# Evicting each expert's result in one ScalarE pass over two PSUM banks

## The chip, the cores and the metric

The kernel runs on one core of a Trainium2 chip. The metric is device time in microseconds. The kernel before takes 1219.69 us, the median of three runs (1216.21 to 1219.79).

## The reference

A two-layer decoder trunk over 512 tokens of width 1024, in float32. Each layer has a mixer (layer 0: a convolution module beside stick-breaking attention; layer 1: a gated position mixer), cross-attention into 256 memory tokens, and a mixture of experts, each with a norm ahead and a residual behind; a final norm ends it. The change touches only the mixture of experts. What that computes:

```
g   = top-1 of 4 groups ; e1, e2 = top-2 of the 4 experts in g       (per token)
h_e = silu(t @ w_gate[e]) * (t @ w_up[e])        w_gate, w_up: 1024 x 256
y   = sum over e in {e1, e2} of gate_e * (h_e @ w_down[e])     w_down: 256 x 1024
```

There are 16 experts in each layer, so 512 tokens give 1024 rows of results.

## The kernel before

Each expert is one block of 128 token slots. The tokens of a block are gathered from DRAM by an indirect DMA (`gather`, line 558), and the result of the block, 128 rows of 1024, is sent back by another (`scatter`, lines 563 to 569), row by row to its place in `ys_dram`. Slots without a token are skipped. When all blocks are scattered, `y_back` is loaded and added to the residual with the gates.

The matrix products are made in a split form: every operand is a rounded part (`_hi`) and a rest (`_lo`), and a product is three matmuls. So every megabyte of weights (a "granule") goes through the same steps. SyncE loads it into one of six slots of a ring, `raw` (line 378 for gate and up, line 381 for down), as soon as TensorE has used the granule that held the slot. ScalarE rounds it (`hi_part`, line 1169) into one of three slots of `w_hi`. VectorE subtracts (`lo_part`, line 1539), and the rest takes the place of the raw weights, `w_lo`. TensorE uses both. A block needs three granules: half of the inner dimension of gate and up, the other half, and down. The last few granules of a layer have places of their own outside the ring and are loaded ahead of the loop.

All engines run the blocks in an order that is written out by hand and pipelined over two blocks. In block b TensorE does the first half of gate and up of expert b (line 1010), the two transposes of the hidden rows of b-1 (line 1017), the eight transposes of the gathered rows of b+1 (line 997), the second half of gate and up of b, and the down product of b-1 (line 1032). `down` has 12 matmuls and leaves 1024 columns in two PSUM banks, 5 and 6. It waits for `w_lo` of its granule, for `hid_lo` of its block (line 1936) and for the eviction of the result before.

ScalarE does in block b: `hid_hi` of b-1 (line 1399), `xs_hi` of b+1 (line 1394), `hi_part` of the next block's first granule, the silu (line 1419), `hi_part` of the next block's second granule, then `y_left` of b-1 (line 1404), which copies bank 5 into the left half of `y_sb`, and after it `hi_part` of the down granule of b. VectorE does: `hid_lo` (line 1936), `xs_lo` (line 1930), `lo_part`, the product of silu and up (line 1954), `lo_part`, then `y_right` of b-1 (line 1942), which copies bank 6 into the right half, and after it `lo_part` of the down granule of b. Both engines work strictly in order.

`y_sb` has two buffers, chosen by the parity of the block. Ahead of `y_left` and `y_right` stands, from the second pair of blocks on, a wait for a scatter:

```
if not first_pair:
    act.wait_ge(*have(f"y_stored{l}_{e}", 16 * i))
y_left(1 - e, entry(l, 3 * e + 1, i)[0])
```

With b = 2i + e, the eviction writes buffer 1 - e, of block b-1; the wait counts scatters out of buffer e, and 16 i of them means that block b-2 has been scattered. The block that used buffer 1 - e last is b-3.

GpSimd issues for each block the gather of b+2, once the transposes of b have been done, and then the scatter of b-2, once both its halves have been evicted.

Of the kernel before, what the change touches and what calls it, by code (L numbers as in the profile page):

```python
# [21 lines left out]
def trunk_program(nc, x, mem, mem_norm_g, norm_mix, norm_xa, norm_ffn, final_norm_g,  # L22
# [8 lines left out]
    _, T, D = x.shape  # L31
# [3 lines left out]
    BANK = 512  # L35
# [39 lines left out]
    for name, n in (("a_even", TT // 2), ("a_odd", TT // 2), ("logits_out", 1), ("logits_t", 1), ("assigned", 1),  # L75
                    ("combined", 2 * TT), ("xs_hi", NE),
                    ("hidden", NE), ("hidden_hi", NE), ("hidden_lo", NE), ("hidden_t_in_psum", NE),
                    ("hots", 2), ("logits", TT),
                    ("overflow_known", 1), ("r_exp", 2), ("r_args", 2), ("ranks", 1),
                    ("silu", NE), ("table", 1), ("table_ready", 1),  # L80
                    ("x_exp", TT * XH), ("x_heads_hi", KD), ("x_heads_in_psum", XH), ("x_heads_lo", KD),
                    ("x_max", XH), ("x_probs", XH), ("x_probs_t", XH), ("x_probs_t_in_psum", XH), ("x_scores", XH),
                    ("xq_ready", 2), ("xs_cleared", 1), ("xs_t_in_psum", NE), ("xs_lo", NE),
                    ("xn_gained", TT), ("y_left", NE),
                    ("y_right", NE), ("kx_ready", 2), ("vx_ready", 2), ("mem_t_in_psum", MT),
                    ("mem_split_hi", KD), ("mem_split_lo", KD), ("h_xa", TT), ("h_ffn", TT), ("h_part_xa", TT),
                    ("h_part_ffn", TT), ("tile_xa", TT - 1), ("tile_ffn", TT - 1)):
        family(name, [(f"{name}{l}", n) for l in range(NL)])
# [403 lines left out]
    def _(pool):  # L492
# [44 lines left out]
        def moe(l):  # L537
            pool.dma_start(gain_b[:], norm_ffn[l:l + 1, :].to_broadcast([P, D])).then_inc(sem(f"gain_loaded{l}"), 16)
            if l == 0:

                pool.wait_ge(*have("x_heads_in_psum0", XH))
                pool.dma_start(mem_tok[:], mem[0].rearrange("(i p) d -> p i d", p=P)
                               ).then_inc(sem("mem_loaded1"), 16)

            pool.wait_ge(*have(f"h_ffn{l}", 1))
            nc.gpsimd.memset(xs[:], 0.0).then_inc(sem(f"xs_cleared{l}"), 1)

            for i in range(TT):
# [13 lines left out]

            def scatter(b):
                pool.wait_ge(*have(f"y_left{l}", b + 1))
                pool.wait_ge(*have(f"y_right{l}", b + 1))
                pool.indirect_dma_start(out=ys_dram[l], in_=y_sb[:, b % 2, :], in_offset=None,  # L566
                                        out_offset=bass.IndirectOffsetOnAxis(ap=dst_i[:, b:b + 1], axis=0),
                                        bounds_check=last_result, oob_is_err=False
                                        ).then_inc(sem(f"y_stored{l}_{b % 2}"), 16)

            gather(0)
            gather(1)
            for b in range(NE):
                if b + 2 < NE:
                    pool.wait_ge(*have(f"xs_t_in_psum{l}", b + 1))
                    gather(b + 2)
                if b >= 2:
                    scatter(b - 2)
            scatter(NE - 2)
            scatter(NE - 1)  # L580
            if l == NL - 1:
                pool.dma_start(fg_b[:], final_norm_g.rearrange("(o d) -> o d", o=1).to_broadcast([P, D])
                               ).then_inc(sem("final_gain_loaded"), 16)
            for s in range(2):
                pool.wait_ge(*have(f"y_stored{l}_{s}", 16 * (NE // 2)))

            pool.wait_ge(*have(f"overflow_known{l}", 1))
            n_over = pool.value_load(nov_i[0:1, 0:1])
            with pool.If(n_over > 0):
                for j in range(OVERFLOW):  # L590
                    pool.wait_ge(*have(f"over_index{l}", 2 * j + 2))
                    e = pool.value_load(own_i[0:1, j:j + 1], min_val=0, max_val=NE - 1)
                    for part in range(3):
                        load_expert(pool, l, e, part, over_w[part][:], sem(f"over_w{l}"))
                    pool.indirect_dma_start(out=xs[:, 0, :], out_offset=None, in_=xn_dram[l],
                                            in_offset=bass.IndirectOffsetOnAxis(ap=idx_c[:, 0:1], axis=0),
                                            bounds_check=last_row, oob_is_err=False
                                            ).then_inc(sem(f"over_x{l}"), 16)
                    pool.wait_ge(*have(f"over_y{l}", 2 * j + 2))
                    pool.indirect_dma_start(out=ys_dram[l], in_=y_sb[:, 0, :], in_offset=None,  # L600
                                            out_offset=bass.IndirectOffsetOnAxis(ap=dst_c[:, 0:1], axis=0),
                                            bounds_check=last_result, oob_is_err=False
                                            ).then_inc(sem(f"over_stored{l}"), 16)
                    pool.wait_ge(*have(f"over_stored{l}", 16 * j + 16))
# [23 lines left out]
    def _(pe):  # L628
# [300 lines left out]
        def experts(l):  # L929
# [90 lines left out]
            def down(e, b, granule_at, first_block):  # L1020
# [1 line left out]
                pe.wait_ge(*have("w_lo_ready", n + 1))  # L1022
                pe.wait_ge(*have(f"hidden_lo{l}", b + 1))
                if not first_block:
                    pe.wait_ge(*have(f"y_left{l}", b))
                    pe.wait_ge(*have(f"y_right{l}", b))
                w = w_hi[:, hs, :], lo_at(slot)
                for half in range(2):
                    for c in range(2):
# [45 lines left out]
                mem_values(1, 1, 2)  # L1075
                pe.wait_ge(*have("vx_ready1", 2))

            pe.wait_ge(*have(f"y_left{l}", NE))
            pe.wait_ge(*have(f"y_right{l}", NE))
            pe.wait_ge(*have(f"overflow_known{l}", 1))  # L1080
            n_over = pe.value_load(nov_i[0:1, 0:1])
            with pe.If(n_over > 0):
# [63 lines left out]
    def _(act):  # L1146
# [209 lines left out]
        def experts(l):  # L1356
# [42 lines left out]
                A(hid_hi[:, e].rearrange("p c n -> p (c n)"), ps[:, 4, 0:2 * P], ACT.Copy  # L1399
                  ).then_inc(sem(f"hidden_hi{l}"), 1)  # L1400

            def y_left(e, n):
                act.wait_ge(*have("w_used", n + 1))
                A(y_sb[:, e, 0:BANK], ps[:, 5, :], ACT.Copy).then_inc(sem(f"y_left{l}"), 1)

            def block_of(i, e, first_pair, last_pair):

                b = 2 * i + e
                last_block = last_pair and e == 1
# [10 lines left out]
                if not last_block:  # L1420
                    hi_part(*entry(l, 3 * e + 3, i))
                if not (first_pair and e == 0):
                    if not first_pair:
                        act.wait_ge(*have(f"y_stored{l}_{e}", 16 * i))
                    y_left(1 - e, entry(l, 3 * e + 1, i)[0])
                if not last_block:
                    hi_part(*entry(l, 3 * e + 4, i))

# [2 lines left out]
            rows_hi(0)  # L1431
            for e in range(2):
                block_of(0, e, True, False)
            with act.Fori(1, MORE) as i:
                for e in range(2):
                    block_of(i, e, False, False)
            for i in range(MORE, NE // 2):
# [3 lines left out]
            n_prep[0] += 3 * NE - 2  # L1441
            if l == 0:
                prep(first["vx1_more"] + 1)
            y_left(1, first[f"moe{l}"] + 3 * NE - 1)
            if l == 0:
                prep(first["c_v"] + 1)
                mem_values_out(1, 1, 2)
# [67 lines left out]
    def _(dve):  # L1515
# [393 lines left out]
        def experts(l):  # L1909
# [27 lines left out]
                                hid_hi[:, e].rearrange("p c n -> p (c n)").bitcast(fp32), ALU.subtract  # L1937
                                ).then_inc(sem(f"hidden_lo{l}"), 1)

            def y_right(e, n):  # L1940
                dve.wait_ge(*have("w_used", n + 1))
                V.tensor_copy(y_sb[:, e, BANK:], ps[:, 6, :]).then_inc(sem(f"y_right{l}"), 1)  # L1942

            def block_of(i, e, first_pair, last_pair):

                b = 2 * i + e
                last_block = last_pair and e == 1
# [9 lines left out]
                                ).then_inc(sem(f"hidden{l}"), 1)  # L1957
                if not last_block:
                    lo_part(*entry(l, 3 * e + 3, i))
                if not (first_pair and e == 0):  # L1960
                    if not first_pair:
                        dve.wait_ge(*have(f"y_stored{l}_{e}", 16 * i))
                    y_right(1 - e, entry(l, 3 * e + 1, i)[0])
                if not last_block:

                    lo_part(*entry(l, 3 * e + 4, i))
# [1 line left out]
            rows_lo(0, 0)  # L1968
            for e in range(2):
                block_of(0, e, True, False)  # L1970
            with dve.Fori(1, MORE) as i:
                for e in range(2):
                    block_of(i, e, False, False)
            for i in range(MORE, NE // 2):
# [3 lines left out]
            n_prep[0] += 3 * NE - 2  # L1978
            if l == 0:
                prep(first["vx1_more"] + 1)  # L1980
            y_right(1, first[f"moe{l}"] + 3 * NE - 1)
            if l == 0:
                prep(first["vx1_more"] + 2)

# [144 lines left out]
```

## Time and profile before

| | us |
|---|---|
| median of three runs | 1219.69 |
| the profiled execution | 1227.29 |
| its span | 1225.7 |
| TensorE busy | 1124.7 |
| VectorE busy | 784.0 |
| ScalarE busy | 547.3 |

The mean granted TensorE clock of the span is 0.972 of full speed. The blocks of experts run from about 510 to 681 us in layer 0 and from about 1028 to 1192 us in layer 1. Busy time of a matmul overlaps with that of the next, so TensorE's work is better read from the times between starts.

### The profile page before, as it was taken

The page shows a single profiled execution, that of the slowest core. Times are in us where ns is not written, and L with a number is a line of the kernel's source. Part 1 is how long each engine was busy: PE and PEld are TensorE (multiplying, and loading weights), DVE is VectorE, ACT ScalarE, POOL GpSimd, SP SyncE. Part 2 cuts the span into 40 slices and gives each one's busy share as a digit, 9 for nine tenths or more (in the row PEclk, how much of TensorE's full clock was granted, in tenths as well). Part 3 has the DMA queues.
Part 4 walks back from the last instruction along what each step waited for, and adds up shares of the span by engine and source line. Part 5 has one row for each costly group of instructions (what it writes and reads, how often), then busy time and mean ns, then how long its engine had stood idle before and what let it go on. Part 6 is the DMA issues. An engine that isn't in the chain of part 4 may idle for free. (4 is left out here: it accounts for less than half of the span.)

```text
span 1225.7 us, 13864 instructions
## 1 busy us (share of the span) xinstructions
PE 1124.7 (92%) x5384; PEld 906.1 (74%) x5384; DVE 784.0 (64%) x874; ACT 547.3 (45%) x587; POOL 144.8 (12%) x120
## 2 busy tenths in 40 slices
PE   6999998999999999998989899999999999999880
PEld 5888885668786788787777678878775877877760
DVE  6279996573624447598979653652544256988975
ACT  5212435443323434477767443232325132876762
POOL 0200000000000000123331100030000011333320
PEclk9999998999999999999999999999999999999995
DMA  8323351002231236689997543312220545999605
GB/s 312 119 79 101 114 196 34 1 1 69 69 103 34 70 109 227 240 320 363 336 331 286 216 181 103 103 53 102 69 103 26 189 160 184 346 369 362 247 33 228
DMA packets 69637, 201.85 MB, mean 165 GB/s; under 512 B 9520, under 2 KB 9776, under 8 KB 65488
## 3 DMA queue, kind: packets, MB, share of 16 engines
q1 hardware_dynamic: 57392, 175.13, 40.1%
q0 software_dynamic: 11904, 25.90, 5.8%
q8 instruction: 36, 0.59, 0.2%
q14 instruction: 17, 0.14, 0.0%
q10 hardware_dynamic: 288, 0.10, 0.0%
HBM read 194.79 MB, written 23.07 MB: 178 GB/s over the span
## 5 line engine op out<-in xcount | busy, mean ns | idle before, releaser
L1539 DVE TENSOR_TENSOR w_lo<-raw,w_hi 128x2048 fp32r<-128x2048 f32 x144 | 328.5, 2287 | 112.7 <-ACT w_hi L1169 111.0
L1169 ACT ACTIVATE w_hi<-raw 128x2048 fp32r<-128x2048 f32 x144 | 275.0, 1915 | 169.6 <-PE ps L658 169.5
L658 PE MATMUL ps<-w_hi,a_hi 128*128 128x512 f32 x336 | 132.8, 395 | 4.6 <-DVE u_c L2090 2.8
L658 PE MATMUL ps<-w_lo,a_hi 128*128 128x512 f32 x336 | 131.5, 391 | 0.0
L658 PE MATMUL ps<-w_hi,a_lo 128*128 128x512 f32 x336 | 131.3, 391 | 0.0
L658 PE MATMUL ps<-a_hi,w_hi 128*128 128x512 f32 x320 | 127.0, 397 | 4.2 <-DVE a_lo L1603 4.2
L658 PE MATMUL ps<-a_lo,w_hi 128*128 128x512 f32 x320 | 126.0, 394 | 0.0
L658 PE MATMUL ps<-a_hi,w_lo 128*128 128x512 f32 x320 | 125.6, 393 | 0.0
L1010 PE MATMUL ps<-w_hi,xs_hi 128*128 128x512 f32 x256 | 105.3, 411 | 5.6 <-DVE w_lo L1539 4.4
L1010 PE MATMUL ps<-w_hi,xs_lo 128*128 128x512 f32 x256 | 100.1, 391 | 0.0
L1010 PE MATMUL ps<-w_lo,xs_hi 128*128 128x512 f32 x236 | 92.5, 392 | 0.0
L1613 DVE TENSOR_TENSOR h<-ps,h 128x512 f32<-128x512 f32 x32 | 21.0, 687 | 96.9 <-PE ps L658 96.9
L566 POOL DMA_INDIRECT ys_dram<-y_sb,dst_i x32 | 56.6, 1770 | 207.2 <-DVE y_sb L1942 207.2
L1646 DVE SCALAR_TENSOR_TENSOR conv_acc<-conv_in,constants,conv_acc 128x512 f32<-128x512 f32 x120 | 80.7, 744 | 0.0
L658 PEld LDWEIGHTS ps<-w_hi,a_hi 128*128 128x128 f32 x336 | 63.4, 189 | 18.4 <-DVE u_c L2090 3.0
L658 PEld LDWEIGHTS ps<-a_hi,w_hi 128*128 128x128 f32 x320 | 60.9, 190 | 18.0 <-DVE a_lo L1603 4.7
L658 PEld LDWEIGHTS ps<-w_hi,a_lo 128*128 128x128 f32 x336 | 63.5, 189 | 13.6 <-issue 0.5
L658 PEld LDWEIGHTS ps<-w_lo,a_hi 128*128 128x128 f32 x336 | 63.5, 189 | 13.4
L658 PEld LDWEIGHTS ps<-a_lo,w_hi 128*128 128x128 f32 x320 | 60.9, 190 | 13.1 <-issue 0.5
L658 PEld LDWEIGHTS ps<-a_hi,w_lo 128*128 128x128 f32 x320 | 60.9, 190 | 13.0
L1032 PE MATMUL ps<-w_hi,hid_hi 128*128 128x512 f32 x128 | 52.6, 411 | 17.5 <-DVE w_lo L1539 14.6
L1010 PEld LDWEIGHTS ps<-w_hi,xs_hi 128*128 128x128 f32 x256 | 48.1, 188 | 23.8 <-DVE w_lo L1539 10.3
(318 smaller groups left out, 1957.4 us busy)
## 6 DMA issues: line engine op xcount, KB each, us to landing
raw<-in_ex_w_gate SPq DMA_DIRECT2D x59, 512.0 KB, 5.2
raw<-in_ex_w_up SPq DMA_DIRECT2D x59, 512.0 KB, 8.3
raw<-in_ex_w_down SPq DMA_DIRECT2D x27, 1024.0 KB, 8.1
raw<-in_ab_w_in SPq DMA_DIRECT2D x10, 1024.0 KB, 10.6
raw<-in_xa_wk SPq DMA_DIRECT2D x8, 1024.0 KB, 4.9
raw<-in_xa_wv SPq DMA_DIRECT2D x8, 1024.0 KB, 4.9
raw<-in_xa_wq SPq DMA_DIRECT2D x8, 1024.0 KB, 4.9
raw<-in_xa_wo SPq DMA_DIRECT2D x8, 1024.0 KB, 4.9
```

Source lines behind the costliest of these rows:

```text
L566: pool.indirect_dma_start(out=ys_dram[l], in_=y_sb[:, b % 2, :], in_offset=None, out_offset=bass.IndirectOffsetOnAxis(ap=dst_i[:, b:b + 1] ...
L658: last = mm(o, lhs, rhs, start=(k == first_k and c == 0), stop=(k == last_k and c == 2))
L1010: last = mm(o, x_part[:, e, k, :], w_part[:, kk], start=(k == 0 and c == 0), stop=(k == KD - 1 and c == 2))
L1032: last = mm(ps[:, 5 + half, :], h_part[:, e, c, :], w_part[:, cut], start=(c == 0 and m == 0), stop=(c == 1 and m == 2))
L1169: A(w_hi[:, hs, :], raw_at(slot), ACT.Copy).then_inc(sem("w_hi_ready"), 1)
L1539: V.tensor_tensor(lo_at(slot)[:, 0:end], raw_at(slot)[:, 0:end], w_hi[:, hs, 0:end].bitcast(fp32), ALU.subtract).then_inc(sem("w_lo_ready" ...
L1613: V.tensor_tensor(h[:, i, cut], ps[:, 4 * s + i, :], h[:, i, cut], ALU.add).then_inc(sem(name), 1)
L1646: V.scalar_tensor_tensor(out=conv_acc[:, m, :], in0=conv_in[:, m, j:j + T], scalar=taps[:, m, j:j + 1], in1=conv_acc[:, m, :], op0=ALU.mul ...
```

## The change

`y_left` and `y_right` become `y_out` on ScalarE, one copy of 128 x 1024 out of both banks. VectorE's copy goes, and with it its wait. The wait ahead of the copy now counts scatters out of the buffer that is written, 1 - e, up to block b-3. With i = 1 and e = 0 there is no such scatter, so the pair of blocks 1 is written out ahead of the loop, which starts at 2 on ScalarE and VectorE. Scatter, `down` and the end of a layer wait for one count in place of two. The last eviction of a layer, which had no wait for a scatter, gets one.

```
-            def y_left(e, n):
+            def y_out(e, n):
                 act.wait_ge(*have("w_used", n + 1))
-                A(y_sb[:, e, 0:BANK], ps[:, 5, :], ACT.Copy).then_inc(sem(f"y_left{l}"), 1)
+                A(y_sb[:, e, :].rearrange("p (a n) -> p a n", a=2), ps[:, 5:7, :], ACT.Copy
+                  ).then_inc(sem(f"y_out{l}"), 1)
...
                 if not (first_pair and e == 0):
-                    if not first_pair:
-                        act.wait_ge(*have(f"y_stored{l}_{e}", 16 * i))
-                    y_left(1 - e, entry(l, 3 * e + 1, i)[0])
+                    if not first_pair and not (second_pair and e == 0):
+                        act.wait_ge(*have(f"y_stored{l}_{1 - e}", 16 * i - 16 * (1 - e)))
+                    y_out(1 - e, entry(l, 3 * e + 1, i)[0])
...
-            with act.Fori(1, MORE) as i:
+            for e in range(2):
+                block_of(1, e, False, False, True)
+            with act.Fori(2, MORE) as i:
...
-            y_left(1, first[f"moe{l}"] + 3 * NE - 1)
+            act.wait_ge(*have(f"y_stored{l}_1", 16 * (NE // 2 - 1)))
+            y_out(1, first[f"moe{l}"] + 3 * NE - 1)
...
-            def y_right(e, n):
-                dve.wait_ge(*have("w_used", n + 1))
-                V.tensor_copy(y_sb[:, e, BANK:], ps[:, 6, :]).then_inc(sem(f"y_right{l}"), 1)
...
-                if not (first_pair and e == 0):
-                    if not first_pair:
-                        dve.wait_ge(*have(f"y_stored{l}_{e}", 16 * i))
-                    y_right(1 - e, entry(l, 3 * e + 1, i)[0])
```

The two waits on the counts of `y_left` and `y_right` in `scatter`, in `down` and behind the last block become one on `y_out` each.

## Rows read from the trace of the kernel before

**Rows 1.** The page, part 1: busy us of each engine (share) xinstructions.

```profile
PE 1124.7 (92%) x5384; PEld 906.1 (74%) x5384; DVE 784.0 (64%) x874; ACT 547.3 (45%) x587; POOL 144.8 (12%) x120
```

**Rows 2.** Chain that ended last, in layer 1: start us, us, what.

```profile
1120.94 9.30 DMA ys_dram<-y_sb,dst_i
...
1130.87 1.88 ACT w_hi L1169
```

**Rows 3.** Waits, layer 0's experts (524 to 690): us in total, times, longest.

```profile
ACT y_sb L1404 <- DMA ys_dram<-y_sb,dst_i: 29.9, 10, 4.7
...
PE ps L1032 <- DVE w_lo L1539: 9.7, 6, 2.7
```

**Rows 4.** Waits, layer 1's experts (1024 to 1194).

```profile
ACT y_sb L1404 <- DMA ys_dram<-y_sb,dst_i: 25.6, 11, 4.3
...
PE ps L1032 <- DVE w_lo L1539: 5.0, 3, 2.1
```

**Rows 5.** Timeline, layer 1: start us, us, instruction [idle before <-what ended it].

```profile
1110.54 1.01 POOL L566 DMA_INDIRECT ys_dram<-y_sb,dst_i  x1 [5.50 <-DVE y_sb L1942]
...
1118.09 0.60 ACT L1404 ACTIVATE y_sb<-ps 128x512 f32<-128x512 f32 x1 [2.10 <-DMA ys_dram<-y_sb,dst_i]
...
1130.34 0.60 ACT L1404 ACTIVATE y_sb<-ps 128x512 f32<-128x512 f32 x1 [4.30 <-DMA ys_dram<-y_sb,dst_i]
...
1132.78 2.29 DVE L1539 TENSOR_TENSOR w_lo<-raw,w_hi 128x2048 fp32r<-128x2048 f32 x1 [1.82 <-ACT w_hi L1169]
...
1135.51 0.47 PE L1032 MATMUL ps<-w_hi,hid_hi 128*128 128x512 f32 x1 [2.11 <-DVE w_lo L1539]
```

**Rows 6.** Timeline of PE: first matmul of some `down` products, both layers.

```profile
526.38 0.39 PE L1032 MATMUL ps<-w_hi,hid_hi 128*128 128x512 f32 x1
...
545.16 0.47 PE L1032 MATMUL ps<-w_hi,hid_hi 128*128 128x512 f32 x1
...
664.80 0.47 PE L1032 MATMUL ps<-w_hi,hid_hi 128*128 128x512 f32 x1 [1.76 <-DVE w_lo L1539]
...
1062.51 0.47 PE L1032 MATMUL ps<-w_hi,hid_hi 128*128 128x512 f32 x1
...
1166.25 0.39 PE L1032 MATMUL ps<-w_hi,hid_hi 128*128 128x512 f32 x1
...
1175.69 0.39 PE L1032 MATMUL ps<-w_hi,hid_hi 128*128 128x512 f32 x1
```

**Rows 7.** Groups by line: shapes xcount | busy us, mean ns | idle before.

```profile
L1539 DVE TENSOR_TENSOR w_lo<-raw,w_hi 128x2048 fp32r<-128x2048 f32 x144 | 328.5, 2287 | 112.7 <-ACT w_hi L1169 111.0 <-DMA ys_dram<-y_sb,dst_i 1.2
L1169 ACT ACTIVATE w_hi<-raw 128x2048 fp32r<-128x2048 f32 x144 | 275.0, 1915 | 169.6 <-PE ps L658 169.5
...
L1942 DVE COPY y_sb<-ps 128x512 f32<-128x512 f32 x32 | 21.8, 682 | 10.6 <-DMA ys_dram<-y_sb,dst_i 6.5 <-PE ps L1032 4.1
...
L1179 ACT ACTIVATE vx<-ps 128x1024 f32<-128x1024 f32 x4 | 4.1, 1025 | 21.3 <-PE ps L658 21.3
```

**Rows 8.** Scatters (line 566) in 530 to 665, then `down` loads (line 381) in 1045 to 1155.

```profile
DMA to landing us min/median/max: 6.6/7.8/9.7
...
DMA to landing us min/median/max: 6.8/8.5/10.1
```

**Rows 9.** Windows: length, busy PE, PEld, DVE, ACT, POOL (instructions), clock, DMA share, GB/s.

```profile
530.00:665.00 135.00, 124.20 (x585) 99.62 (x584) 116.45 (x89) 95.82 (x89) 44.01 (x24) 0.97 0.95 345
1045.00:1155.00 110.00, 104.41 (x502) 83.33 (x500) 98.38 (x75) 81.17 (x76) 37.89 (x22) 1.00 0.97 354
1050.00:1080.00 30.00, 29.57 (x146) 23.87 (x145) 27.28 (x21) 21.39 (x21) 10.18 (x6) 1.00 1.00 377
...
575.00:580.00 5.00, 2.67 (x8) 1.89 (x7) 4.80 (x4) 5.00 (x6) 3.08 (x2) 0.79 1.02 410
```

**Rows 10.** Timeline, SP and ACT: the last ring load of layer 1 and its rounding.

```profile
1148.40 0.33 SPq L381 DMA_DIRECT2D raw<-in_ex_w_down  x1
...
1159.83 1.91 ACT L1169 ACTIVATE w_hi<-raw 128x2048 fp32r<-128x2048 f32 x1
```

More of the change, by code:

```diff
@@ L83, in trunk_program @@
                     ("xq_ready", 2), ("xs_cleared", 1), ("xs_t_in_psum", NE), ("xs_lo", NE),
-                    ("xn_gained", TT), ("y_left", NE),
-                    ("y_right", NE), ("kx_ready", 2), ("vx_ready", 2), ("mem_t_in_psum", MT),
+                    ("xn_gained", TT), ("y_out", NE), ("kx_ready", 2), ("vx_ready", 2), ("mem_t_in_psum", MT),
                     ("mem_split_hi", KD), ("mem_split_lo", KD), ("h_xa", TT), ("h_ffn", TT), ("h_part_xa", TT),
@@ L563, in scatter @@
             def scatter(b):
-                pool.wait_ge(*have(f"y_left{l}", b + 1))
-                pool.wait_ge(*have(f"y_right{l}", b + 1))
+                pool.wait_ge(*have(f"y_out{l}", b + 1))
                 pool.indirect_dma_start(out=ys_dram[l], in_=y_sb[:, b % 2, :], in_offset=None,
@@ L1024, in down @@
                 if not first_block:
-                    pe.wait_ge(*have(f"y_left{l}", b))
-                    pe.wait_ge(*have(f"y_right{l}", b))
+                    pe.wait_ge(*have(f"y_out{l}", b))
                 w = w_hi[:, hs, :], lo_at(slot)
@@ L1076, in experts @@
                 pe.wait_ge(*have("vx_ready1", 2))
-            pe.wait_ge(*have(f"y_left{l}", NE))
-            pe.wait_ge(*have(f"y_right{l}", NE))
+            pe.wait_ge(*have(f"y_out{l}", NE))
             pe.wait_ge(*have(f"overflow_known{l}", 1))
@@ L1400, in hidden_hi, with block_of @@
                   ).then_inc(sem(f"hidden_hi{l}"), 1)
-            def y_left(e, n):
+            def y_out(e, n):
                 act.wait_ge(*have("w_used", n + 1))
-                A(y_sb[:, e, 0:BANK], ps[:, 5, :], ACT.Copy).then_inc(sem(f"y_left{l}"), 1)
-            def block_of(i, e, first_pair, last_pair):
+                A(y_sb[:, e, :].rearrange("p (a n) -> p a n", a=2), ps[:, 5:7, :], ACT.Copy
+                  ).then_inc(sem(f"y_out{l}"), 1)
+            def block_of(i, e, first_pair, last_pair, second_pair=False):
                 b = 2 * i + e
@@ L1938, in hidden_lo, with block_of @@
                                 ).then_inc(sem(f"hidden_lo{l}"), 1)
-            def y_right(e, n):
-                dve.wait_ge(*have("w_used", n + 1))
-                V.tensor_copy(y_sb[:, e, BANK:], ps[:, 6, :]).then_inc(sem(f"y_right{l}"), 1)
-            def block_of(i, e, first_pair, last_pair):
+            def block_of(i, e, first_pair, last_pair, second_pair=False):
                 b = 2 * i + e
@@ L1970, in experts @@
                 block_of(0, e, True, False)
-            with dve.Fori(1, MORE) as i:
+            for e in range(2):
+                block_of(1, e, False, False, True)
+            with dve.Fori(2, MORE) as i:
                 for e in range(2):
@@ L1980, in experts @@
                 prep(first["vx1_more"] + 1)
-            y_right(1, first[f"moe{l}"] + 3 * NE - 1)
             if l == 0:
```

## The prediction
> **What bounds the kernel now.** I read the page's busy times first. TensorE is busy 92% of the span and the evictions' two engines 64% and 45% [rows 1], so moving 0.7 us of copying from VectorE to ScalarE can't matter by its amount; it can matter only through what it holds up. The chain that ended last says where: in layer 1's blocks of experts it runs through a scatter for 9.30 us and from its landing straight into ScalarE's rounding of a weight granule [rows 2]. The waits put a size to it. ScalarE stands before `y_left` for a scatter 10 times in layer 0, 29.9 us together, and 11 times in layer 1, 25.6 us, and TensorE's `down` waits for `w_lo` 9.7 and 5.0 us [rows 3, 4]. The timeline shows one such chain [rows 5]: `y_left` is let go at 1130.34 after 4.30 us of idling, the rounding behind it runs, VectorE's subtraction starts at 1132.78 after 1.82 us, and TensorE's `down` starts at 1135.51 after 2.11 us. So the stall of ScalarE, though that engine is 71% busy here (21.39 of 30 us [rows 9]), reaches TensorE.
>
> The scatter that let it go was the one issued at 1120.94, of block b-2, out of the other buffer. The one that read the buffer to be written was issued at 1110.54, and it had landed by 1118.09, when the eviction before, which waits for just that scatter, started [rows 5]. That is 12 us before 1130.34. The wait asks for one scatter more than the data need.
>
> How much is there to gain? Take the time between the first matmuls of `down` [rows 6]. In layer 0, between the third and the fourteenth (11 cycles) it is 664.80 - 545.16 = 119.64 us, 10.88 a block; the first two took (545.16 - 526.38) / 2 = 9.39. In layer 1, between the third and the thirteenth (10 cycles) it is 1166.25 - 1062.51 = 103.74 us, 10.37 a block, and the next one, when the loads are over, took 9.44. So TensorE's own floor is about 9.45 us, and above it lie 119.64 - 11 x 9.45 = 15.7 us in layer 0 and 103.74 - 94.5 = 9.2 us in layer 1, 24.9 in all. Part of layer 0's excess is clock: in 575 to 580 TensorE, idle for nearly half of it, has a granted clock of 0.79, some of that time at the lower of its levels of 1.2 and 2.4 GHz [rows 9]; without the stall ahead of it that goes too.
>
> **The change part by part.**
>
> The wait. The new one is for a scatter issued two blocks before. Scatters take 6.6 to 9.7 us to land [rows 8]; from the issue at 1110.54 to the moment when ScalarE came to that buffer's next eviction (1130.34 - 4.30 = 1126.04) there are 15.5 us, and with cycles 0.5 to 1 us shorter, some 14. Every one of the 21 stalls should go. What stands behind the waiting copy on ScalarE is the rounding of the down granule, and that is what the chain above waits for, so the excess goes with them unless something else is late.
>
> The copy. ScalarE's copies of 128 x 1024 out of two banks take 1.025 us, its 128 x 512 ones 0.60 [rows 5, 7]: +0.425 us a block. It stands ahead of the rounding of the down granule. Is that covered? From the end of a `down`, the chain is 1.0 us of copy and start-up, 1.9 of rounding, 2.3 of subtraction [rows 7] and some 0.4 for `hid_lo`, 5.6 us; the next `down` comes 9.45 less its own 2.8, so 6.7 us, after. It fits by about 1 us. Were the cover gone, the price would be 32 x 0.425 = 13.6 us. VectorE's copy goes, 0.68 us a block [rows 7], 7% of a cycle, on an engine that is 91% busy (27.28 of 30 [rows 9]). It stood just ahead of the subtraction of the down granule and made up for its lateness; now that subtraction waits for ScalarE, 0.4 us later, instead. From above this relief is worth 32 x 0.68 = 21.8 us if VectorE set the pace, from below nothing; as the floor of 9.45 us was reached with the copy in place, I take nothing.
>
> The scatters start earlier, as they wait for one engine's copy instead of the later of two. That costs GpSimd nothing: 10.18 us busy in 30 [rows 9]. The pair of blocks that is written out ahead of the loop and the second operation on a wait's register are a few instructions on two engines; I take 0, and not over 0.5 us for both layers, as nothing in the trace is priced for it.
>
> The last scatter of a layer stood behind two copies side by side (0.60 and 0.68) and now stands behind one of 1.025: +0.34 us in layer 1, where it is on the chain to the end, and nothing sure in layer 0, where VectorE's half came behind other work. I take 0.4 us.
>
> What is late next: the loads. In 1050 to 1080 the DMA engines are busy all of the time and move 377 GB/s; over all of 1045 to 1155 it is 354 at a share of 0.97, in layer 0 345 at 0.95 [rows 9]. A block moves 354 x 10.37 = 3.67 MB in layer 1 and 345 x 10.88 = 3.75 MB in layer 0, weights, gather and scatter together. At TensorE's floor that would ask for 3.67 / 9.45 = 388 GB/s and 397. The ring gives little slack: the load of the last `down` granule was issued at 1148.40 and rounded from 1159.83 [rows 10], 11.4 us later, about one cycle and a bit, and such loads take 6.8 to 10.1 us to land [rows 8]. So a backlog can't grow for more than about 2 us before ScalarE waits for `raw`, and I let the DMA set the cycle in the middle of the loops. At 377, the best that lasts for 30 us, the cycle is 3.67 / 377 = 9.73 us in layer 1 and 3.75 / 377 = 9.95 in layer 0. The bounds: the floor of 9.45 if the DMA can do more (5 us at 410 have been seen [rows 9]), and 354 / 0.97 = 365 and 345 / 0.95 = 363 GB/s, 10.05 and 10.33 us, if a full share moves no more than the mean of these stretches does.
>
> A rule weighs in on this. The Trainium skill, HBM Reference, Specifications (TRN2), says that a core streaming alone reaches about 425 GB/s, and each of two some 358. This kernel runs on one core, so by the first figure the cycle would be the floor and 8.3 us more would be gained than below; by the second, 10.25 us in layer 1, the gain would be about 11 us smaller. The 30 us at 377 with all DMA engines busy agree with neither, and the sum goes by them.
>
> **The sum.** Layer 0: 119.64 - 11 x 9.95 = 10.2 us. Layer 1: 103.74 - 10 x 9.73 = 6.4 us. Less 0.4 for the last scatter: 16.2 us. Everything behind the blocks starts from the last scatter and moves with it. The profiled execution took 1227.29 us and would take 1211.1. It is 7.6 us, 0.6%, above the median of the runs; taken off the median of 1219.69 the forecast is 1203.5 us.
>
> **The rivals.**
>
> The DMA carries it (A). Loads keep up at 388 to 397 GB/s and TensorE runs at its floor: 24.9 - 0.4 = 24.5 us, 1195.2. For it: 5 us windows at 410, and the floor met twice. Against: these windows follow a stall, when loads have piled up. Chance 0.2. The higher figure of the Trainium skill's HBM Reference speaks for this one.
>
> The DMA carries less (B). At 365 and 363 GB/s the gain is 119.64 - 113.6 = 6.0 and 103.74 - 100.5 = 3.2, less 0.4: 8.8 us, 1210.9. For it: in layer 0 the share is 0.95 with only 345 GB/s, so little idle time is left to fill. Against: 377 for 30 us. ScalarE would then wait for `raw`. Chance 0.15. That page's lower figure lies beyond this one, on the same side.
>
> The wait is replaced by one just like it (D): `raw` lands so late that nothing but the name of the releaser changes, 0 to 2 us gained, 1218.7. No wait of ScalarE or VectorE for `raw` stands among the long ones now, which speaks against it. Chance 0.05.
>
> Slower (C). The copy of both banks comes onto the chain. It decides from the point at which scatters land later than 14 us after their issue, or `y_out` starts over 1 us after the end of `down`: then the stall stays and each block is longer by 0.425 us, +13.6 us, 1233.3. It would also be the case in which the change doesn't do what it says. Scatters would have to take half as long again as the slowest seen. Chance 0.05.
>
> **How the numbers follow.** The forecast, with cycles between 9.6 and 9.95 us, has 0.55. The range reaches from a little under A to a little over B, 1194 to 1213, and leaves out C, D and the outer ends of A and B. This kernel's runs tell a change from none at about 0.3%, 3.7 us. Forecast, A and B lie beyond that on the fast side, 0.9, of which 0.02 goes to a B that comes out worse: faster 0.88; D and that: same 0.07; slower 0.05.
>
> **What would show it.** The waits of ScalarE before `y_sb` for `ys_dram` should be gone in both layers, and the chain should hold no scatter but the last of a layer. `y_sb` should be written by ScalarE alone at 1.02 to 1.03 us. Cycles of `down` between 9.6 and 10 us, GB/s of 370 to 385 at a share near 1, and a few new waits of ScalarE's rounding for `raw` would show the DMA as the next bound; cycles of 9.45 without such waits rival A. TensorE's clock should not fall below 0.95 in any 5 us of the blocks. The prediction fails if ScalarE still waits for scatters, if VectorE's subtraction waits longer for ScalarE than now, or if the time saved in the blocks is given back behind them.

## The result, and the profile after

The change gains 5.9 us where 16.2 were forecast: a median of 1215.74 us (20 runs, 1211.65 to 1218.73) against 1221.62 for the kernel before in the runs beside it (20, 1216.21 to 1228.51). The ratio is 0.995, with an interval of 0.9938 to 0.9963. That is faster, as forecast, by more than the 0.3% that the prediction named as the least that can be told, but the time lies above the range of 1194 to 1213, and 12.2 us above the forecast of 1203.5. The profiled execution of the new kernel took 1215.73 us (span 1214.0), so it stands for its median.

What the change was to do, it did. From the page of the new kernel, engines (busy us, share, instructions) and two groups of part 5 (busy us, mean ns of one | idle before):

```profile
PE 1122.9 (92%) x5384; PEld 904.3 (74%) x5384; DVE 767.0 (63%) x842; ACT 563.7 (46%) x587; POOL 148.9 (12%) x120
...
L1539 DVE TENSOR_TENSOR w_lo<-raw,w_hi 128x2048 fp32r<-128x2048 f32 x144 | 328.6, 2287 | 122.8 <-ACT w_hi L1165 121.8
L1165 ACT ACTIVATE w_hi<-raw 128x2048 fp32r<-128x2048 f32 x144 | 275.0, 1915 | 206.7 <-PE ps L656 169.4
```

VectorE has 32 instructions fewer than in [rows 1] and is busy 17.0 us less; ScalarE has as many as before, and is busy 16.4 us more. But ScalarE's rounding (line 1165), as long as in [rows 7], now idles 206.7 us ahead of its 144 instructions instead of 169.6, and VectorE's subtraction 122.8 instead of 112.7. The waits of ScalarE in the stretch of layer 0's experts, and of layer 1's, say for what (us in total, times, longest):

```profile
ACT w_hi L1165 <- DMA raw<-in_ex_w_up: 11.6, 13, 1.7
...
ACT w_hi L1165 <- DMA raw<-in_ex_w_down: 7.0, 9, 0.9
...
ACT w_hi L1165 <- DMA raw<-in_ex_w_up: 11.4, 11, 1.6
...
ACT w_hi L1165 <- DMA raw<-in_ex_w_down: 6.8, 9, 0.9
```

The rows `y_sb <- DMA ys_dram` of [rows 3, 4], 55.5 us together, are gone in both layers. In their place the rounding waits for its weights, 18.6 and 18.2 us, in many pieces of under 2 us. The kernel before had no such wait of ScalarE in either stretch. TensorE's timeline shows what is left of the cycle (start us, us, instruction; the first matmul of the sixth and the fourteenth `down` of layer 0, the fifth and the fourteenth of layer 1):

```profile
573.17 0.40 PE L1029 MATMUL ps<-w_hi,hid_hi 128*128 128x512 f32 x1
...
656.21 0.39 PE L1029 MATMUL ps<-w_hi,hid_hi 128*128 128x512 f32 x1
...
1070.81 0.39 PE L1029 MATMUL ps<-w_hi,hid_hi 128*128 128x512 f32 x1
...
1164.22 0.39 PE L1029 MATMUL ps<-w_hi,hid_hi 128*128 128x512 f32 x1
```

(656.21 - 573.17) / 8 = 10.38 us a block in layer 0, and (1164.22 - 1070.81) / 9 = 10.38 in layer 1. The cycles ahead of these, five in layer 0 and four in layer 1, are at the floor, 9.3 to 9.5 us, while the ring of loaded granules has a lead to use up; ScalarE first waits for `raw` at 1065.6 us in layer 1. The windows of the two slow stretches, of one ahead of the second, and of the second without its end (length, busy time of PE, PEld, DVE, ACT and POOL with instructions, granted clock, DMA share, GB/s):

```profile
570.00:645.00 75.00, 70.77 (x335) 55.30 (x334) 62.89 (x43) 58.34 (x52) 26.96 (x14) 1.00 0.98 356
1075.00:1145.00 70.00, 66.33 (x315) 52.13 (x315) 58.96 (x41) 55.02 (x49) 26.59 (x14) 1.00 0.96 348
1040.00:1070.00 30.00, 30.00 (x149) 24.79 (x148) 27.78 (x20) 25.75 (x23) 13.02 (x7) 1.00 1.00 379
...
1070.00:1132.00 62.00, 58.35 (x277) 45.92 (x276) 51.43 (x36) 48.70 (x43) 22.80 (x13) 1.00 0.99 359
```

The last load into the ring goes out at 1136.5 us, so the 348 GB/s of the second row hold some time with little left to load. While loads run (rows 1 and 4), the DMA engines are busy all but 1 to 2% of the time and move 356 and 359 GB/s. The 379 of the third row is the same kind of stretch as the 377 of [rows 9] on which the forecast went: it falls into the cycles that live on the lead. TensorE's granted clock is 1.00 in all four; the dips that [rows 9] showed are gone with the stalls.

### The profile page after: what moved, and what is told of

The parts are those of the page before. It is cut to its first block and busy times, and to the rows that moved or that the text cites. A ratio compares the mean times of both kernels' runs of the same rounds, so it can differ in the third digit from the quotient of the medians.

```text
span 1214.0 us, 13683 instructions
## 1 busy us (share of the span) xinstructions
PE 1122.9 (92%) x5384; PEld 904.3 (74%) x5384; DVE 767.0 (63%) x842; ACT 563.7 (46%) x587; POOL 148.9 (12%) x120
## 5 line engine op out<-in xcount | busy, mean ns | idle before, releaser
L1539 DVE TENSOR_TENSOR w_lo<-raw,w_hi 128x2048 fp32r<-128x2048 f32 x144 | 328.6, 2287 | 122.8 <-ACT w_hi L1165 121.8
L1165 ACT ACTIVATE w_hi<-raw 128x2048 fp32r<-128x2048 f32 x144 | 275.0, 1915 | 206.7 <-PE ps L656 169.4
L564 POOL DMA_INDIRECT ys_dram<-y_sb,dst_i x32 | 59.9, 1873 | 185.3 <-ACT y_sb L1400 185.3
L656 PEld LDWEIGHTS ps<-w_hi,a_lo 128*128 128x128 f32 x336 | 63.5, 189 | 13.6 <-issue 0.5
L632 PE MATMUL ps<-before,ones_r 128*128 128x512 f32 x208 | 55.2, 419 | 10.7 <-DVE ones_r L1617 4.4
```

The costliest lines, as they stand in the source:

```text
L632: mm(ps[:, bank, :].rearrange("p (a n) -> p a n", n=P), ones_r[:], before[:].unsqueeze(1).to_broadcast([P, BANK // P, P]), start=True, sto ...
L656: last = mm(o, lhs, rhs, start=(k == first_k and c == 0), stop=(k == last_k and c == 2))
L1165: A(w_hi[:, hs, :], raw_at(slot), ACT.Copy).then_inc(sem("w_hi_ready"), 1)
L1539: V.tensor_tensor(lo_at(slot)[:, 0:end], raw_at(slot)[:, 0:end], w_hi[:, hs, 0:end].bitcast(fp32), ALU.subtract).then_inc(sem("w_lo_ready" ...
```

## The experiments

All cycles below are measured alike: from the first matmul of the first `down` of a layer to that of the fifteenth, 14 cycles, in the profiled execution. At TensorE's floor of 9.4 us they take 131 us.

| kernel | median us (runs) | ratio to before, interval | layer 0 | layer 1 |
|---|---|---|---|---|
| before, the prediction's profile | 1221.62 (20) | 1 | 147.58 | 140.53 |
| e3, before once more | 1221.96 (1) | | 146.00 | 138.37 |
| after | 1215.74 (20) | 0.995, 0.9938 to 0.9963 | 138.89 | 139.37 |
| e9, after once more | 1214.78 (11) | 0.9939, 0.9915 to 0.9963 | 139.84 | 138.15 |
| e1, the wait alone | 1208.37 (6) | 0.991, 0.9878 to 0.9942 | 137.37 | 136.51 |
| e10, the wait alone once more | 1210.96 (6) | 0.9898, 0.9871 to 0.9925 | 137.63 | 135.43 |
| e2, the copy alone | 1216.31 (12) | 0.9958, 0.9938 to 0.9979 | 138.70 | 138.27 |
| e5, scatter later | 1210.70 (6) | 0.9902, 0.9873 to 0.9931 | 136.89 | 135.65 |
| e6, left half copied | 1213.44 (6) | 0.9928, 0.9902 to 0.9954 | 138.40 | 138.84 |
| e7, after, loads spread | 1199.64 (5) | 0.9814, 0.9787 to 0.9841 | 131.19 | 131.34 |
| e8, wait alone, loads spread | 1198.73 (5) | 0.9803, 0.9777 to 0.983 | 131.13 | 131.16 |
| e11, before, loads spread | 1223.74 (12) | 1, 0.9976 to 1.0023 | 146.49 | 136.00 |

### The two halves of the change, each alone

**e1** keeps the two copies side by side, one on each engine, and changes only what they wait for:

```
-                    if not first_pair:
-                        act.wait_ge(*have(f"y_stored{l}_{e}", 16 * i))
+                    if not first_pair and not (second_pair and e == 0):
+                        act.wait_ge(*have(f"y_stored{l}_{1 - e}", 16 * i - 16 * (1 - e)))
...
+            act.wait_ge(*have(f"y_stored{l}_1", 16 * (NE // 2 - 1)))
             y_left(1, first[f"moe{l}"] + 3 * NE - 1)
```

and the same for `y_right` on VectorE. **e10** is the same kernel again, run on one chip with e9, the changed kernel again with no edit.

> The two half copies of before stay on ScalarE and VectorE; only the wait ahead of them is the changed one (block b-3, the buffer that is written). Theory W (the wait is all of the gain, the loads set the cycle behind it): ratio to before 0.994 to 0.996, as the whole change has it, no wait of ScalarE for ys_dram, waits for raw in their place, cycles of down near 10.4 us. Rival R (VectorE's relief is the gain, and the wait would have been hidden by the loads): ratio 0.999 to 1.001.

> The wait alone once more, beside the kernel after. Theory S: 0.988 to 0.992 of before. If the two are within 0.2% of each other, what the one copy costs isn't shown by times.

> The kernel after once more, on the same chip as the next. Theory S: 0.994 to 0.996 of before, and 0.3 to 0.7% slower than the wait alone.

The wait alone gains 1221.94 - 1208.37 = 13.6 us and, the second time, 1222.13 - 1210.96 = 11.2: more than the whole change, by 7.4 us against its first median and by 3.8 beside it on one chip. The intervals overlap a little, but five of e1's six runs lie under all 20 of the change, and all six of e10 under nine of e9's eleven. e10's ratio came out as expected; e9's 0.9939 lies just under its 0.994 to 0.996, and 0.3% behind e10, as expected. The stalls for scatters are gone in it too, and waits for `raw` have come, but less of them. Waits of ScalarE in e1, layer 0, then layer 1:

```profile
ACT w_hi L1169 <- DMA raw<-in_ex_w_up: 9.9, 18, 1.2
...
ACT w_hi L1169 <- DMA raw<-in_ex_w_down: 5.6, 9, 0.9
...
ACT w_hi L1169 <- DMA raw<-in_ex_w_up: 8.6, 17, 1.2
...
ACT w_hi L1169 <- DMA raw<-in_ex_w_down: 4.9, 9, 0.8
```

15.5 and 13.5 us stand against 18.6 and 18.2 in the whole change, and in layer 0 its loads move faster (the window of 570 to 645, columns as above):

```profile
570.00:645.00 75.00, 71.00 (x341) 57.21 (x340) 68.09 (x53) 57.52 (x52) 25.66 (x15) 1.00 0.98 365
```

Both theories of e1 missed: the one that the wait gains nothing by itself outright, the other by its size, as it put the wait alone at 0.994 to 0.996 and not ahead of the whole change. So the change's other half, one copy in place of two with all that follows from it, takes back part of what the wait gains.

**e2** is that other half alone: `y_out` as in the change, with the old wait ahead of it.

```
             def y_out(e, n):
                 act.wait_ge(*have("w_used", n + 1))
                 A(y_sb[:, e, :].rearrange("p (a n) -> p a n", a=2), ps[:, 5:7, :], ACT.Copy
...
-                    if not first_pair and not (second_pair and e == 0):
-                        act.wait_ge(*have(f"y_stored{l}_{1 - e}", 16 * i - 16 * (1 - e)))
+                    if not first_pair:
+                        act.wait_ge(*have(f"y_stored{l}_{e}", 16 * i))
```

> The copy of both banks by ScalarE, with the old wait (block b-2, the other buffer). Theory W: ratio to before 0.999 to 1.004, the stalls before y_sb remain some 50 us in all. Rival R: ratio 0.994 to 0.997.

**e3** is the kernel before with no edit, profiled a second time.

> The kernel before, profiled once more. The first profiled execution took 1227.29 us, and 20 runs have a median of 1221.62. If that execution had more of the stalls than most, this one should come out near 1221 with stalls of ScalarE before y_sb under 50 us in all and cycles of down in layer 0 under 10.7 us. If the stalls are the same in every execution, 55 us again, and the rest of the difference lies outside the blocks of experts.

The copy alone gains 5 to 6 us (0.9958). That lies in rival R's range, but not for R's reason, as e1 had shown the wait to be worth more still. The waits of ScalarE in e2, layer 0 and layer 1, show where from:

```profile
ACT y_sb L1400 <- DMA ys_dram<-y_sb,dst_i: 13.5, 11, 2.1
...
ACT y_sb L1400 <- DMA ys_dram<-y_sb,dst_i: 9.4, 9, 2.0
```

and in e3:

```profile
ACT y_sb L1404 <- DMA ys_dram<-y_sb,dst_i: 29.3, 10, 4.9
...
ACT y_sb L1404 <- DMA ys_dram<-y_sb,dst_i: 24.2, 10, 3.1
```

The stalls fall from 53.5 us to 22.9 with the wait untouched, where the theory that the wait is all had them stay at some 50. The scatter that is waited for no longer stands behind VectorE's half, so it starts sooner, in the middle blocks 5.5 us (median) after the first matmul of `down`, where in e3 it is 7.3. (VectorE's relief may have a part in the gain; no run here parts the two.) With the old wait an earlier scatter is a gain, and the two halves are two ways to the same stall. They don't add up: 5 to 6 us, 11 to 14 us, and together 6. Beside the one copy, the shorter wait is worth nothing that can be told: 1216.31 us without it, 1215.74 with it.

e3 also says something of the base. Its stalls are nearly those of [rows 3, 4] (53.5 us for 55.5, where under 50 were expected), yet it took 1221.96 us, the median of the 20 runs, where the profile that the forecast went by took 1227.29. Of these 5.3 us, 3.7 lie in the 28 cycles of the table (147.58 + 140.53 - 146.00 - 138.37). In the very stretches that the forecast was summed over (11 cycles and 10, as in [rows 6]) e3 took 117.25 and 100.32 us, 2.4 and 3.4 less: 5.8 of the 24.9 us above the floor belonged to that one execution. Against e3 the changed kernel's 28 cycles are 284.37 - 278.26 = 6.1 us shorter, close to the 5.9 us of the medians, and all of that lies in layer 0 (7.1); in layer 1 they are 1.0 us longer.

### What the DMA can carry

**e4** leaves all computing out: the same weights in the same granules, 48 a stage, with six in flight, then three, then three beside a gather and a scatter of 64 rows for every three granules.

```
+        IN_FLIGHT = (6, 3, 3)
...
+                back = n - IN_FLIGHT[s]
+                if back >= 0:
+                    landed(sp, s, back)
```

**e12** has three in flight throughout, with only the gather beside them, then only the scatter, then a plain load and store of as many bytes in place of the pair.

```
+                if s == 0:
+                    pool.indirect_dma_start(out=xs[:, r, :], ...
+                elif s == 1:
+                    pool.indirect_dma_start(out=ys_dram[r], in_=y_sb[:, r, :], ...
+                else:
+                    pool.dma_start(xs[0:64, r, :], x[0, 0:64, :])
+                    pool.dma_start(ys_dram[r][0:64, :], y_sb[0:64, r, :])
```

> The transfers by themselves, no compute: 48 expert granules in three stages, with 6 granules in flight, with 3, and with 3 beside a gather and a scatter of 64 rows for every three granules. Theory B (bandwidth is the limit): 355 to 370 GB/s in all three stages. Rival Q (the ring's depth is the limit, loads wait on each other's landing): the first stage over 385 GB/s and the second under 365. Rival M (the mix with row-wise writes costs more than its bytes): the second stage over 380 and the third 355 to 365.

> Transfers alone, no compute, 48 granules in each of three stages, 3 in flight: beside a row-wise gather of 64 rows for every three granules, beside a row-wise scatter of 64 rows, and beside a plain load and a plain store of as many bytes on the same queue. Loads alone moved 413 GB/s, with gather and scatter some 350. If the writes are what costs: first stage over 395, second under 370, third under 370. If it is the row-wise form with its skipped rows: first and second 370 to 390, third over 395.

Windows of e4, one for each stage (length, GpSimd's busy time, granted clock, DMA share, GB/s):

```profile
30.00:130.00 100.00, 0.00 (x0) 1.00 1.02 414
150.00:250.00 100.00, 0.00 (x0) 1.00 1.02 411
290.00:420.00 130.00, 25.27 (x25) 1.00 0.94 351
```

and of e12:

```profile
30.00:150.00 120.00, 13.84 (x14) 1.00 1.01 386
165.00:290.00 125.00, 13.65 (x14) 1.00 1.01 383
310.00:450.00 140.00, 14.53 (x28) 1.00 1.02 374
```

Weights alone move at 414 GB/s, and at 411 with half as many in flight, so for weights alone three in flight are enough. Beside gather and scatter the same engines move 351, with no compute at all. The first and the last gather of that stage:

```profile
269.67 1.18 POOL L110 DMA_INDIRECT xs<-in_x,idx  x1 [265.22 <-DMA raw<-in_ex_w_up]
...
426.04 1.02 POOL L110 DMA_INDIRECT xs<-in_x,idx  x1 [8.67 <-DMA raw<-in_ex_w_up]
```

(426.04 - 269.67) / 15 = 10.4 us for the transfers of a block, as long as a slow cycle of the changed kernel. So with three granules in flight the mix alone is enough for such a cycle. Either of the two takes the rate to 385, and a plain load and store of as many bytes to 374, so other traffic costs more than its bytes, and the row-wise pair, at 351, costs more than the plain one. Neither expectation of e12 came out as put. How much is owed to each stays open: the stage with both moves less at a share of 0.94 than any other at 1.01 or 1.02, and the plain pair was tried at one size only. Six granules in flight beside gather and scatter were not tried, and 351 is no ceiling for the mix: e5, below, moves 370 and more. Of e4's theories the one that lays it to the mix comes nearest; its 355 to 365 for the third stage lie a little above the 351.

### When the scatter goes out

**e5** is the changed kernel with each scatter but a layer's last two held back until VectorE has prepared the next `down` granule, some 4 us:

```
             def scatter(b):
                 pool.wait_ge(*have(f"y_out{l}", b + 1))
+                if b + 1 < NE - 1:
+                    late = entry(l, 3 * ((b + 1) % 2) + 4, (b + 1) // 2)[0]
+                    pool.wait_ge(*have("w_lo_ready", late + 1))
```

> The kernel after, with each scatter (but the last two of a layer) also waiting until VectorE has subtracted the next down granule, some 6 us after the end of down; in the kernel after it is issued 1.5 us after it, right behind the load of a down granule. Theory S (the earlier scatter shares the DMA engines with that load, whose landing is on the loop of the ring, and so eats what the shorter wait gained): ratio to before 0.990 to 0.992 as with the wait alone, landing of down loads back from 13.0 to 12 us, cycles of 10.0 to 10.1. Rival C (the longer copy on ScalarE costs it): ratio stays 0.995, cycles of 10.3 to 10.5.

Holding it back gains: 0.9902, whose interval ends at 0.9931, below that of the change. That is as theory S had it; the 0.995 of its rival C didn't come. What moved is the landing of the `down` load. In the changed kernel's timeline of layer 1, the load, GpSimd's scatter, the gather that follows it, and the rounding that waited for the load:

```profile
1094.57 0.33 SPq L380 DMA_DIRECT2D raw<-in_ex_w_down  x1
...
1096.85 2.02 POOL L564 DMA_INDIRECT ys_dram<-y_sb,dst_i  x1 [4.98 <-ACT y_sb L1400]
...
1099.17 1.01 POOL L557 DMA_INDIRECT xs<-xn_dram,tok_i  x1 [0.31 <-PE ps L995]
...
1108.02 1.91 ACT L1165 ACTIVATE w_hi<-raw 128x2048 fp32r<-128x2048 f32 x1 [0.91 <-DMA raw<-in_ex_w_down]
```

and in e5:

```profile
1100.08 0.33 SPq L380 DMA_DIRECT2D raw<-in_ex_w_down  x1
...
1106.80 1.01 POOL L567 DMA_INDIRECT ys_dram<-y_sb,dst_i  x1 [7.46 <-DVE w_lo L1542]
...
1108.11 1.02 POOL L557 DMA_INDIRECT xs<-xn_dram,tok_i  x1 [0.30 <-issue]
```

In the changed kernel the scatter goes out 2.3 us behind the load (1.3 to 2.7 in seven blocks), in e5 6.7, in e1 4.2 to 5.0. The gather moved with it, from 4.6 us behind the load to 8.0. The `down` loads of 1080 to 1140, from issue to landing, in the changed kernel:

```profile
DMA to landing us min/median/max: 12.6/13.0/13.4
```

in e5, and then in e1:

```profile
DMA to landing us min/median/max: 10.9/11.6/12.6
```

```profile
DMA to landing us min/median/max: 11.3/11.4/12.2
```

With that, the same share of the DMA moves more. e5's windows, to be set beside 356 and 359 in the changed kernel:

```profile
570.00:645.00 75.00, 70.82 (x342) 57.08 (x341) 64.41 (x45) 60.29 (x52) 16.83 (x15) 1.00 0.98 371
...
1070.00:1132.00 62.00, 59.21 (x286) 47.78 (x285) 54.70 (x39) 51.52 (x44) 17.96 (x13) 1.00 0.98 370
```

The landing is part of a loop. Rounding (1.9 us), subtraction (2.3), `hid_lo` (0.4) and `down` (3.0) follow it, and only then is a slot of the ring free for the next load. The loop takes two blocks (the slot of the `down` load of 1084.86 us is loaded again at 1105.30), so a microsecond of landing can make a cycle half a microsecond longer. Landings shorter by 1.4 to 1.6 us go here with cycles shorter by 0.2 to 0.4.

So e5 shows that with the scatter, and the gather behind it, sent out later the loads move faster and the cycle is shorter. Whether the scatter or the gather does it, by which part of the DMA, and whether the longer landing is the cause of the longer cycle or comes with it, no run here tells.

**e6** puts the other suspect to the test, the length of the copy. It is the changed kernel with the right half of the result not copied from the fourth block on (the scatter sends what the buffer held), so the copy is short and the scatter as early as in the change.

```
+                if not both:
+                    A(y_sb[:, e, 0:BANK], ps[:, 5, :], ACT.Copy).then_inc(sem(f"y_out{l}"), 1)
+                    return
```

> The kernel after, with the copy of the right half left out from the fourth block of a layer on (stale columns are scattered), so ScalarE's copy takes 0.6 us and the scatter stays early. Theory S: ratio to before stays 0.994 to 0.996, as the scatter is as early as before. Rival C: 0.990 to 0.992.

By time it can't be told: 0.9928 lies between the ranges of the two theories, with an interval that overlaps those of the change and of e5. By the blocks it can: 138.40 and 138.84 us against 138.89 and 139.37, and the `down` loads of the same stretch land as late as in the change:

```profile
DMA to landing us min/median/max: 12.9/13.3/13.5
```

So a shorter copy doesn't bring the cycle back, and a later scatter does. (e6's scatter goes out a little nearer to the load than the change's, 1.5 to 1.9 us behind it in this stretch; a small gain from the shorter copy could hide behind that.)

### Less to carry in the middle

Some granules of a layer lie in buffers outside the ring, loaded ahead of the blocks. In all kernels so far these are a layer's last granules, three in layer 0 and seven in layer 1. **e7** and **e8** spread them over the layer, in the changed kernel and in e1, with the loops written out, so that the ring has fewer loads to carry in the middle. **e11** does the same to the kernel before.

```
-    EXTRA = [{45: 148, 46: 104, 47: 120}, {41: 148, 42: 104, 43: 120, 44: 128, 45: 136, 46: 172, 47: 180}]
+    EXTRA = [{17: 148, 26: 104, 35: 120}, {17: 148, 26: 104, 35: 120, 14: 128, 22: 136, 30: 172, 39: 180}]
...
-            with act.Fori(2, MORE) as i:
-                for e in range(2):
-                    block_of(i, e, False, False)
-            for i in range(MORE, NE // 2):
+            for i in range(2, NE // 2):
```

> The kernel after, with the loops written out and the granules that have places outside the ring spread over the blocks (17, 26, 35 in layer 0; 14, 17, 22, 26, 30, 35, 39 in layer 1) instead of at the end, so the DMA has fewer bytes to move per block and moves them until the end. Theory B (the loads' rate sets the cycle in the middle): cycles fall to 9.4 to 9.7 us, in layer 1 above all, and the time to 1200 to 1206. If the cycle is set by something else of the ring than bytes per time (scatter beside a down load), cycles stay over 10 and the time within 3 us of 1215.7.

> The same spreading in the kernel with the changed wait alone and two half copies. Theory B: 1198 to 1203. If the loads don't matter there: 1207 to 1210, as with the wait alone. Theory S says that it stays ahead of the spread kernel with the one copy, by 2 us or more.

> The kernel before, old wait and two half copies, with the granules outside the ring spread over the blocks as in the two spread kernels. It tells what the shorter wait is worth where the loads don't set the cycle. If the stalls are the cause of their own: 1207 to 1214, 8 to 15 us more than the spread kernels with the changed wait, stalls before y_sb over 25 us. If scatters land soon enough once there are fewer loads: within 2 us of 1199, stalls under 10 us.

Windows of e8, layer 0 and layer 1 (columns as above):

```profile
545.00:645.00 100.00, 100.00 (x487) 81.85 (x486) 97.56 (x74) 82.72 (x75) 33.46 (x21) 1.00 0.97 360
1045.00:1145.00 100.00, 100.00 (x491) 81.96 (x490) 97.76 (x75) 81.31 (x75) 32.79 (x20) 1.00 0.88 322
```

and of e7:

```profile
545.00:645.00 100.00, 100.00 (x487) 81.69 (x486) 91.95 (x63) 86.58 (x75) 37.12 (x20) 1.00 0.97 357
1045.00:1145.00 100.00, 100.00 (x485) 81.65 (x484) 92.38 (x64) 86.59 (x75) 36.08 (x21) 1.00 0.87 321
```

TensorE is busy 100.00 of 100.00 us in all four: every cycle is at its floor, 131.1 to 131.3 us for 14. The rate is no higher than before, 321 to 360 GB/s; the floor now asks for no more. That the loops are written out is not the gain: so are e11's, and a cycle at the floor took 9.35 us with the loops and 9.4 without. So the loads set the cycle of the changed kernel. With them out of the way it hardly matters when the scatter goes out: 1199.64 and 1198.73 us, the same within their intervals, where a lead of 2 us or more was expected for e8. e7's cycles came out as expected, and its time 0.4 us under its range; e8's time lies in its range. Nor does VectorE's copy matter: the engine is 98% busy with it, 92% without, and TensorE doesn't wait for either.

e11 gains nothing by the spreading alone, where 1207 to 1214 us were expected. Its waits of ScalarE, layer 0 and layer 1, are still those of the kernel before:

```profile
ACT y_sb L1398 <- DMA ys_dram<-y_sb,dst_i: 28.9, 10, 5.6
...
ACT y_sb L1398 <- DMA ys_dram<-y_sb,dst_i: 14.8, 8, 3.4
```

So with the loads able to follow, the shorter wait is worth 1223.74 - 1198.73 = 25.0 us, and the whole change 24.1. That is near rival A's 24.5 us, but not by its way: the floor is met with fewer bytes a block, not with 388 to 397 GB/s. e8, at 0.9803, beats both the kernel before and the changed one, by 22 and 17 us.

## Why the prediction was wrong

**Right: which wait goes and what comes next.** All 21 stalls for scatters are gone; `y_out` takes 1.02 us, as priced from [rows 7]; the clock stays at 1.00 in the blocks; and ScalarE's waits for `raw` name the next bound that the text named. (The chain of the new profile can't be read for this. It reaches back only to the last scatter of layer 1, at 1182.13 us.) The price of nothing for the longer copy held as far as e6's cycles tell, and that for VectorE's relief where loads don't limit (e7 beside e8); where they do, no run takes the relief by itself. The size failed in three places.

**The step "the scatters start earlier ... costs GpSimd nothing" looked at the wrong party.** GpSimd indeed had time. But the scatter comes out 2 us behind the `down` load, where in e1 it is 4 or more, the gather follows it, and the loads, which already limit, move slower. From the same matmuls as in [rows 6] the changed kernel took 111.23 and 102.06 us: gains of 119.64 - 111.23 = 8.4 and 103.74 - 102.06 = 1.7 us, where 10.2 and 6.4 stood, so 6.5 us too few. With the scatter held back (e5) the gains are 10.0 and 5.3 us, 15.3 - 10.1 = 5.2 more. With the wait alone (e1), which also leaves the copy and VectorE's part as they were, they are 9.6 and 3.9, 13.5 - 10.1 = 3.4 more; in time e1 and e10 are ahead by 7.4 and 3.8 us. So a term that was put at nothing is by either measure the larger part of what the cycles fell short. Rival C had the new copy take something back, but by its length and with the stall for scatters staying; neither was so.

**The term "what is late next" was too small besides.** The cycles were to be 9.95 us in layer 0 and 9.73 in layer 1 and came to 10.11 and 10.21. The step that failed here is the choice of 377 GB/s, "the best that lasts for 30 us". In these 30 us, as in all blocks of the kernel before, ScalarE waited for no load, and the changed kernel shows the same 379 as long as its ring has a lead, before it falls to 359. A DMA share of 0.95 to 1 was read as a limit on the time left, when what a full share moves depends on what is moved (414 with weights alone, 351 with gather and scatter, e4) and on when it goes out (356 in the changed kernel, 371 in e5, both at 0.98). Rival B's 365 and 363 were nearer, and e1 shows 365 in 570 to 645, but for the change as a whole even they were too high. It was luck that layer 0's gain still lies nearer the forecast's 10.2 than B's 6.0: three of its eleven cycles ran at the floor on the lead, which the sum didn't count, and the eight behind took 10.38 us each.

**The base.** The sum was made in an execution of 1227.29 us and taken off the median as it stood. Against that execution the changed kernel's profile is 1227.29 - 1215.73 = 11.6 us shorter; against the median of before, 5.9. 3.7 us of the difference were longer cycles in that one execution (e3), which the change could not save in the others. The prediction noted the distance of 7.6 us to the median but put none of it into the blocks, where e3, 5.3 us shorter in all, is 5.8 shorter in the stretches of the sum. The median it was taken off, of three runs, was 1.9 us under that of the 20. So of the 12.2 us between forecast and result 1.9 are that median, 5.7 that execution, and 4.6 the change itself: 6.5 in the cycles, less 1.9 by which the rest of the two profiles came out better than the sum.

**The rule.** The prediction said that its 30 us at 377 GB/s agreed with neither figure of the Trainium skill, HBM Reference, Specifications (TRN2), about 425 alone and 358 for each of two. e4 corrects that reading: weights alone, at 414 and 411, come near the first. That the blocks move 356 and 359 isn't the second, as one core runs here, and e5 moves 371 and 370 with the same transfers.

The sentence that the prediction fails "if VectorE's subtraction waits longer for ScalarE than now" came true: 112.7 us of idling became 122.8, handed on from ScalarE's waits for `raw`.

## What to carry to other kernels

Profile the kernel before a second time, before summing over one execution of it. When a wait goes and a transfer becomes the next bound, price it by what its engines move over the whole stretch at full share, beside the traffic that will be there, not by the best window, which may live on buffers filled earlier. When an edit lets a transfer start sooner, ask which other transfers it goes out beside and whether those lie on a loop; the engine that issues it is the least of it. And where loads set the pace of a loop, buffers outside the ring are worth most inside it: the same three or seven moved from the end to the middle gained 16 us in the changed kernel, and nothing in the kernel before, whose wait hid it.

## What the runs showed of the hardware

Sixteen DMA engines at a share of 0.94 to 1.02 moved 351, 374, 383, 386 or 414 GB/s, according to what went beside the weights (e4, e12), and in the blocks, at 0.98 and with the same transfers, 356 or 371, according to when the scatter and gather went out (the changed kernel, e5); a share near 1 is no rate. Weights with three granules in flight moved as fast as with six (411 and 414). Where loads limit, a scatter issued 1.3 to 2.7 us behind a 1 MB load went with a landing of 13.0 us (median, layer 1, the changed kernel), where 4.2 to 6.9 us behind it went with 11.4 and 11.6 (e1, e5). Where they don't, no such tie shows: in e7, in 570 to 645, the `down` loads landed after 9.6 to 10.4 us with the scatter 1.4 us behind, and after 9.3 to 11.8 with it 4.1 us behind.
